# Second half of the key lookups moved from beside peer_u rows to beside peer_v rows, with two PSUM banks for each kind of lookup

### What does this kernel compute?

```python
idx, gates = peer_retrieve(n, w_query, sub_keys)      # (T, 8, 16) experts and gates for each token
ue = take(u_table, idx)                               # 128 rows of 2048 floats for each token
a = gelu(einsum('td,thkd->thk', n, ue)) * gates       # one coefficient for each use
ve = take(v_table, idx)
h = h + einsum('thk,thkd->td', a, ve)
out = rmsnorm(h, g_final)
```

### What does the change do?

No instruction's work changes. VectorE does the lookups 32 to 63, `twins(1)`, and the coefficients and splits of pairs 2 and 3 after the last u row, among the `seconds`. TensorE issues the matching `lookups(10..15)` ahead of v rows 8, 12 and 16, and reaches `second_lookups` earlier. The first kind of lookup has the banks `ps_x[0]` and `ps_x[1]`, the second `ps_x[2]` and `ps_s`, so each is filled two sets ahead where it was three.

```diff
+        second_ps = [ps_x[2], ps_s]
...
-                at_key = ps_x[n // FOUR % 3][:, n % FOUR * P:n % FOUR * P + P]
+                at_key = ps_x[n // FOUR % 2][:, n % FOUR * P:n % FOUR * P + P]
...
-                if i and k == 12:
+                if i in (1, 2) and k == 12:
                     coefficients(i - 1)
...
-                if 43 < n < 60:
-                    lookup(HALF + 2 * (n - 44))
-                    lookup(HALF + 2 * (n - 44) + 1)
-                if n == 60:
-                    twins(1)
-                    split(2)
-                if n in (61, 62):
-                    seconds(n - 61)
+                if n in (58, 60, 62):
+                    seconds((n - 58) // 2)
...
-            seconds(2)
-            coefficients(PAIRS - 1)
-            split(PAIRS - 1)
+
             seconds(3)
             for n in range(HALF, HALF + TOPK):
-                gone_sum(n)
+                lookup(n)
             seconds(4)
             for n in range(HALF + TOPK, TILES):
+                lookup(n)
+            twins(1)
+            seconds(5)
+            for i in (2, 3):
+                coefficients(i)
+                split(i)
+            seconds(6)
+            for n in range(HALF, HALF + TOPK):
                 gone_sum(n)
-            for s in range(5, SETS):
+            seconds(7)
+            for n in range(HALF + TOPK, TILES):
+                gone_sum(n)
+            for s in range(SETS // 2, SETS):
                 seconds(s)
...
             def lookups(s):
-                if s >= 3:
-                    pe.wait_ge(lk_ok, FOUR * (s - 2))
+                if s >= 2:
+                    pe.wait_ge(lk_ok, FOUR * (s - 1))
...
             def second_lookups(s):
-                if s >= 3:
-                    pe.wait_ge(c2_ok, s - 2)
+                if s >= 2:
+                    pe.wait_ge(c2_ok, s - 1)
...
-            for s in range(11):
+            for s in range(SETS // 2):
                 lookups(s)
             gone_table(0)
-            for s in range(11, 13):
-                lookups(s)
             gone_table(1)
-            for s in range(13, SETS):
+            for s in range(SETS // 2, SETS // 2 + 2):
                 lookups(s)
             pe.wait_ge(tab_ok, 2)
-            pe.wait_ge(lk_ok, TILES)
-            for s in range(3):
+            for s in range(2):
                 second_lookups(s)
             for n in range(TILES):
                 i, k, m = n // TOPK, n % TOPK, TILES + n
                 if k % FOUR == 0:
-                    if n in (4 * FOUR, 5 * FOUR):
-                        gone_table(n // FOUR - 2)
-                    pe.wait_ge(fc_ok, n // FOUR + 1)
-                    if n // FOUR + 3 < SETS:
-                        second_lookups(n // FOUR + 3)
+                    g = n // FOUR
+                    if g in (7, 8):
+                        gone_table(g - 5)
+                    if g == SETS // 2:
+                        for s in range(g, g + 2):
+                            second_lookups(s)
+                    pe.wait_ge(fc_ok, g + 1)
+                    if g not in (6, 7) and g + 2 < SETS:
+                        second_lookups(g + 2)
+                    if g in (2, 3, 4):
+                        for s in range(2 * g + 6, 2 * g + 8):
+                            lookups(s)
```

More of the change, by code:

```diff
@@ L826, in seconds @@
                 for n in uses:
-                    at_key = ps_x[s % 3][:, n % FOUR * P:n % FOUR * P + P]
+                    at_key = second_ps[s % 2][:, n % FOUR * P:n % FOUR * P + P]
                     ins = dve.scalar_tensor_tensor(at_key, iota[:, :], ab[:, 1, n:n + 1], at_key, ALU.is_equal, ALU.mult,
@@ L1117, in lookups @@
             def lookups(s):
-                if s >= 3:
-                    pe.wait_ge(lk_ok, FOUR * (s - 2))
+                if s >= 2:
+                    pe.wait_ge(lk_ok, FOUR * (s - 1))
                 for n in range(FOUR * s, FOUR * s + FOUR):
-                    ins = pe.matmul(ps_x[s % 3][:, n % FOUR * P:n % FOUR * P + P], oat[:, n], tab[:, 0], start=True, stop=True)
+                    ins = pe.matmul(ps_x[s % 2][:, n % FOUR * P:n % FOUR * P + P], oat[:, n], tab[:, 0], start=True, stop=True)
                 ins.then_inc(lk_ps, 1)
```

### What did one profiled run look like?

How to read it: one execution, slowest core, us unless ns; L and a number is a source line. 1 busy time by engine, 2 the same in 40 slices (tenths; PEclk the granted TensorE clock), 3 DMA queues, 4 the chain that set the end, 5 groups by cost and what they waited for, 6 DMA issues and landing times.

```text
span 786.9 us, 7861 instructions; the slowest of 8 cores (779.6 to 786.9 us)
## 1 busy us (share of the span) xinstructions
PE 612.9 (78%) x2908; PEld 322.0 (41%) x2908; DVE 307.8 (39%) x810; ACT 185.8 (24%) x492; POOL 199.0 (25%) x137
## 2 busy tenths in 40 slices
PE   3999968788899999878757565464652899998765
PEld 1544523333456654333324454454552336443211
DVE  2011010111002120101658998659999927222101
ACT  0110100111212001002103999950780000000001
POOL 3000000000000000000225467739487452443300
PEclk9999988999999999999985656565585899999998
DMA  9999999999999999999999999999999699999993
GB/s 275 333 340 343 337 337 341 337 340 342 339 338 334 340 341 342 336 340 340 329 341 333 342 334 342 337 333 335 337 319 338 217 326 339 345 318 338 342 343 107
DMA packets 37065, 257.11 MB, mean 327 GB/s; under 512 B 5372, under 2 KB 5500, under 8 KB 6012
## 3 DMA queue, kind: packets, MB, share of 16 engines
q1 hardware_dynamic: 18514, 132.29, 49.9%
q0 software_dynamic: 18432, 124.05, 46.7%
q10 hardware_dynamic: 80, 0.26, 0.2%
HBM read 266.24 MB, written 0.52 MB: 339 GB/s over the span
## 4 chain that ended last, share of the span: by engine, by line
DMA 40%; PE 34%; DVE 12%; ACT 11%; issue 2%; SPq 1%; POOL 0%; POOLq 0%; ACTq 0%
DMA w_raw<-weights 33%; PE ps_g L1174 10%; DMA raw_slots<-peer_v,v_idx 7%; PE ps_g L923 7%; PE ps_g L937 6%; ACT dist L481 5%; DVE raw_slots L844 5%; ACT ob L488 3%; DVE ps_x L712 2%; DVE z_slot L844 2%; PE ps_x L997 2%; PE ps_t L947 2%; PE ps_s L977 2%; ACT oa L484 2%; PE ps_x L1143 2%
## 5 line engine op out<-in xcount | busy, mean ns | idle before, releaser
L937 PE MATMUL ps_g<-w_raw,op 128*64 128x512 f32 x512 | 125.4, 617 | 28.6 <-DMA w_raw<-weights 27.5
L319 POOL DMA_INDIRECT z_slot<-peer_u,idx x18 | 31.1, 1727 | 406.4 <-DVE idx L696 370.3
L844 DVE SCALAR_TENSOR_TENSOR raw_slots<-raw_slots,n 128x2048 f32<-128x2048 f32 x41 | 93.2, 2288 | 9.2 <-DMA raw_slots<-peer_u,idx 9.0
L319 POOL DMA_INDIRECT raw_slots<-peer_u,idx x41 | 81.9, 1997 | 19.0 <-issue 11.8
L1174 PE MATMUL ps_g<-raw_slots,foldc 128*64 128x512 f32 x320 | 75.4, 609 | 10.6 <-DMA raw_slots<-peer_v,v_idx 10.6
L937 PEld LDWEIGHTS ps_g<-w_raw,op 128*64 128x64 f32 x512 | 34.0, 139 | 88.9 <-issue 52.5
L923 PE MATMUL ps_g<-w_raw,xg 128*128 128x512 f32 x128 | 59.0, 621 | 12.0 <-DMA w_raw<-weights 12.0
L324 POOL DMA_INDIRECT raw_slots<-peer_v,v_idx x40 | 43.7, 1092 | 64.4 <-PE ps_g L1174 38.6
L947 PEld LDWEIGHTS ps_t<-cst,ysb 128*128 128x128 f32 x304 | 37.6, 194 | 33.1 <-issue 30.7
L937 PE MATMUL ps_g<-w_raw,hgd 128*64 128x512 f32 x128 | 35.6, 682 | 17.7 <-DMA w_raw<-weights 13.8
L362 ACT ACTIVATE ysb<-ps_g 128x512 f32<-128x512 f32 x20 | 11.9, 597 | 157.7 <-PE ps_g L937 157.7
(11 more groups left out here) (198 smaller groups left out, 778.8 us busy)
## 6 DMA issues: line engine op xcount, KB each, us to landing
w_raw<-weights SPq DMA_DIRECT2D x120, 1024.0 KB, 33.7
memf<-mem_f SPq DMA_DIRECT2D x1, 2048.0 KB, 36.3
x_fm<-x_win SPq DMA_DIRECT2D x1, 1024.0 KB, 7.4
poolw<-pool_w SPq DMA_DIRECT2D x1, 1024.0 KB, 27.3
keyf<-keys SPq DMA_DIRECT2D x1, 1024.0 KB, 29.8
raw_slots<-peer_u,idx POOLq DMA_INDIRECT x41, 22.3
raw_slots<-peer_v,v_idx POOLq DMA_INDIRECT x40, 18.9
z_slot<-peer_u,idx POOLq DMA_INDIRECT x18, 20.8
```

The costliest lines, as they stand in the source:

```text
L319: pool.indirect_dma_start(slot[n % SLOTS], None, peer_u, bass.IndirectOffsetOnAxis(ap=idx[:, i, k:k + 1], axis=0)).then_inc(rows_in[n % SL ...
L844: dve.scalar_tensor_tensor(rows, rows, 1.0, n3[:, :], ALU.mult, ALU.mult, accum_out=dots[:, i, k:k + 1]).then_inc(dot_ok, 1)
L937: ins = pe.matmul(bank[half, :], a, w, start=j == 0 and n < 2, stop=last and n >= 2)
```

### How long did it take before?

| | |
|---|---|
| median of 3 runs (lowest, highest) | 782.74 us (782.34, 787.05) |
| the profiled execution, its own time | 788.65 us |
| span of its slowest core (2) | 786.9 us |
| fastest core (1) | 779.6 us |
| TensorE matmuls busy | 612.9 us (78%) |
| VectorE busy | 307.8 us (39%) |
| ScalarE, GpSimd busy | 185.8 us, 199.0 us |
| DMA moved | 257.11 MB, mean 327 GB/s |

### Faster or slower?

The edit saved 0.5% of the run time.

The changed kernel took 780.44 us (median, 779.15 to 782.02) where the kernel before took 783.97 (782.21 to 787.05), 14 runs each: a ratio of 0.995, 95% interval 0.9939 to 0.9961, or 3.5 us. Forecast were 3.5 us and "within 1%". Occasions differ more than the kernels: in three more comparisons, each on one chip at one time, the kernel before took 788.3, 784.4 and 794.0 us, and the changed one, in the last two, had ratios of 0.997 (0.9957 to 0.9984) and 0.9974 (0.9954 to 0.9995). A few executions of every kernel fall in a slower state, in which the cores of one die show a lower granted clock; ratios, medians and mean spans from here on leave them out. The change is worth 0.2 to 0.5%: 0.5 on the first occasion, 0.2 to 0.3 on the others. Unless it is said otherwise, only runs of one occasion are set against each other.

What follows compares the result with a forecast made beforehand. DMA at some 340 GB/s was taken to bound the kernel, with a hole around 610 to 630 us on starved cores; two thirds of a possible 5.1 us, 3.5, off 782.74 gave 779.2 us, range 774.4 to 784.4.

Steps and rivals of the forecast that it cites:

- Point 1: VectorE ahead of the last u dot: net 9.9 us less work, that dot ending at 610.7 instead of about 620.6.
- Point 2: TensorE's first v row: starts near 602.7 instead of 615.78, 13 us earlier, so the DMA hole closes.
- Points 3 and 4: Beside v rows: lookups fit with 6 us of slack; TensorE's 11 us standstill at v rows 28 and 32 costs 0.
- signs of being wrong: New slice under 0.9, TensorE waiting for foldc, GpSimd for v_idx, or a hole-free core over 2 us shorter.
- C: Rival, slower: TensorE reaches v rows 28 to 35 at least 6 us later, late engines starve; 788.7 us, chance 0.12.
- My reserve: TensorE's standstill at v rows 28 to 35 could come 6 us later than reckoned before late engines starve.
- Point 5: Two banks per kind of lookup: 3.2 us for each refill against 2.08 us for a fill, so nothing waits.
- What the hole was worth: DMA hole at 610 to 625 us: 6.8 us by the mean share, 5.3 by the last-landing parts.
- Core 4 gains nothing and stays at 781.8: Core 4, without a hole, keeps its span and becomes the slowest, limiting the profiled execution's gain to 5.1 us.
- the two thirds of 5.1: Gain in the timed runs, between 0 and 5.1 us, taken as 3.5 us: 782.74 to 779.2.
- B: Rival: cores without a hole already set the time; gain 0 to 1 us, 782.3 us, chance 0.22.
- A: Rival: the whole hole, 7.9 us, comes back on the slowest core; 774.8 us, chance 0.13.

Runs made afterwards that it cites:

- On C: Third occasion, both kernels unchanged on one chip: kernel before 794.04 us, changed kernel 792.02 (ratio 0.9974).
- four fills: Changed kernel with the fills of sets 8 and 9 made four times each, lengthening TensorE's standstill at v row 32: 784.50 us, ratio 0.9997.
- eight fills: Changed kernel with the fills of sets 8 and 9 made eight times each, lengthening TensorE's standstill at v row 32: 797.84 us, ratio 1.0189.
- on B: Second occasion, both kernels unchanged on one chip: kernel before 784.44 us, changed kernel 781.95 (ratio 0.997).

### Why was the prediction right, and where it wasn't?

The sign came out, and the size in the main: 3.5 us forecast, 3.5 measured on the first occasion and 1.5 to 2.5 on the others. That it hit to the tenth was luck, as the last point shows.

- **Point 1, VectorE 9.9 us earlier at the last dot.** Right: 9.8 on core 2 from the dot of row 43 to that of row 63. On C it is 8.3 in the mean, as the changed kernel's last dots wait 1.5 us there for their rows. What nothing had prepared was the shift of the first dots: 610.7 was forecast for the last dot's end and 603.4 came.
- **Point 2, the first v row at 602.7.** It came at 597.4 on core 2; with the 6.5 us of the shift added it is 603.9. The hole closed, as forecast.
- **Points 3 and 4.** v rows 8, 12 and 16 started at 619.7, 629.6 and 639.6 (623, 633 and 643.6 forecast), gone_table(3) and the fills made 11 us, and nothing showed in the DMA line. One of the forecast's signs of being wrong showed all the same, TensorE waiting 1.00 us for `foldc` ahead of v row 32; it lies inside the 11 us that point 4 had counted. C fell: it needed TensorE 6 us later, and the runs with a longer standstill show 8 us still free. My reserve was nearly right (6), its reason, two rows of the late engines, was not what ran out.
- **Point 5, two banks cost nothing.** True in the new order, not by itself: 1.94 us of wait and a last dot 2.3 us later in the old one. I had bounded the refill against one dot and four lookups and not looked for what else stands between two fills in TensorE's row.
- **What the hole was worth.** The rule from the Trainium skill (DMA: Bandwidth & Descriptors, section Why a DMA increments its semaphore by 16 and not by 1), that a row is there only when its last part has landed, is borne out in size: the hole of the first profile, 6.6 us by the shares on core 2, gave back 4 on core 7, and 6 us of hole with four fills cost 2 to 3. In the trace's semaphore events the sixteen parts of the last v row land over 7.2 us on core 7 before, where it had a hole, and over 12.4 after; on core 4, with no hole in either, over 10.7 and 10.5, and with eight fills over 4.6. On core 7 before, the first and the last part of a row lie 8.1 us apart at v row 0, 1.1 at v row 10, in the hole, and 8.8 again at v row 42: a hole lets the late engines catch up. That this is why a small hole is nearly free fits all runs; no view here separates the engines' own work, so it is argued and not shown.
- **The step that failed** is the reading of core 4: "Core 4 gains nothing and stays at 781.8". The forecast treated cores with and without a hole as two kinds, took the latter's span as a floor, and named a gain there of over 2 us as what would refute it. Core 4 came to 777.1 and core 1 to 774.6. The refutation doesn't stand either: the same kernel gave core 1 776.8 and core 5 783.8 in the next profile, with the holes on other cores. The first profile could have told: five of its eight cores had the hole (shares of 0.83 to 0.87 from 600 to 640), and three of the five, cores 0, 3 and 6, had spans of 782.0, 782.2 and 780.8, at most 0.4 us over core 4's 781.8. The forecast had set only cores 2 and 7 against core 4. In the 23 executions of the kernel before on B the span of any one core varies over 5.7 to 10.6 us, so 781.8 was no floor, and the two thirds of 5.1 that gave 3.5 had no better ground than that a starved core is often the slowest. B, which rested on the same floor, fell with it on the first occasion, where the gain's interval is 3.1 to 4.8 us; on C the interval, 0.4 to 3.7, reaches into its 0 to 1. A fell by 3.5 against 7.9.

### What carries over to other kernels?

Where a ring of slots feeds from one engine to the next, find the last use of the first phase: everything on its engine ahead of it that the first phase doesn't need can go behind it, and is worth only what goes past the point at which the line of transfers runs dry; put it back in doses, and the bend shows how much there is to have. When rotating buffers are cut, look at what stands between two fills in the producer's order, not at the fill's length alone. Don't take one core's span in one execution for a floor: profile the same kernel twice before reading a few us out of a core.

### What did the runs show of the hardware?

The same kernel took 784.0, 788.3, 784.4 and 794.0 us on four occasions, and the page's full slices went at some 340 GB/s in the first and some 335 on C. Which cores starve changes from one execution to the next. GpSimd's issue of one gather took 0.98 to 1.10 us where VectorE ran no dot and 2.21 to 2.48 where it ran dots (the earlier trace rows and the landings above). And of a hole in the mean DMA share worth 6 us, only 2 to 3 us reached the end, but of one of 18.5 us, 16 to 17.
